# Moving GpSimd's state and cache work, one block's transposes and the last K tiles of a hybrid decoder step

## The chip, the cores and the metric

The kernel runs on the 8 cores of one Trainium2 chip. The cores don't exchange data: each has its own 64 prompt tokens (with up to 448 tokens before them recomputed where it needs them) and one sample sequence of 8 tokens, and each streams all the weights. The time is the device time of the slowest core, in microseconds. Before the change the median of 3 runs is 262.56 us (261.57 to 263.33).

## The reference, cut to what matters

One step of a one-layer hybrid decoder on a prompt of 512 tokens and 8 sample sequences of 8 tokens with 2048 cached positions each:

```python
h = rmsnorm(x, norm_attn)
proj = h @ w_in                      # 1024 -> q 384, kv 256, rope 32, z 512, conv 1024, dt 8
# A: latent attention, 8 heads, causal; the sample also sees its paged cache
s = (q_abs . c_kv + q_pe . k_pe) * scale;  p = softmax(mask(s));  o_lat = p . c_kv;  o_attn = o_lat . w_uv
# B: Mamba-2 mixer: causal conv of 4 taps + silu, chunked scan with decays, D skip,
#    gate silu(z), grouped rmsnorm
y = ssd(...) + d_skip * xs;  g = y * silu(z);  o_ssm = rmsnorm_groups(g) * ssm_norm
x = x + concat(o_attn, o_ssm) @ w_out
u = relu(rmsnorm(x, norm_mlp) @ w_up);  x = x + (u * u) @ w_down     # 1024 -> 4096 -> 1024
y = rmsnorm(x, norm_final)
```

Outputs are y, the new latents and rope keys, the new SSM states and the last three inputs of the convolution. Everything is float32; the kernel keeps that accuracy by splitting operands into a high part of type fp32r and a low part (the rest), and making three products: high by high, high by low, low by high.

## The kernel before

Each engine has its own program in the kernel, written out by hand in order, and they meet at semaphores. A wait holds back everything behind it on its engine.

**Head.** SyncE loads the first window block and x in four pieces. TensorE, which has nothing to do yet, makes seven warm-up products of `mean_d` by `pack` into a bank that is free (L1397); it waits for GpSimd's fills of both (L381, L382). ScalarE makes the high part of x (L509), VectorE the low part (L829), and TensorE's first product of the first tile (L1271) waits for that. The sum of squares of x follows inside the third window (L1290).

**Window.** Nine column blocks of the input projection that need all 520 tokens run through `window(g)` on TensorE (L1260), with high parts from ScalarE and low parts from VectorE. VectorE makes the convolution's taps, ScalarE the silu, and `to_tokens(n)` turns the n-th finished block from channels to tokens on TensorE (L1360, L1361); ScalarE copies the result out of the one bank pair that all of these use (L565, L566), so `to_tokens(n)` waits for the copy of block n-1 (`nat_evac`).

**Scores and scan.** `prompt_scores(i, a)` makes the scores of two heads in two K halves (L1485, L1488, L1491) and puts the eight products of a z block (L1371) between them. Before the third scores stand `to_tokens(4)` and `to_tokens(5)`. Then come the scan's products: the prior states (L1526), the read of the state (L1544, L1545), the fourth scores, the products within the chunk (L1555). GpSimd scales the prior tokens' values (L311, L440, L444), and then scales the two states `hp` and `h0` by their decays (L449), for which it waits for `gated`, the gate's product on VectorE (L1067). On VectorE the skip products (L1063) and the gate come after the fourth maximum; ScalarE's normalisation of the fourth probabilities (L637), the square of the gated values (L662), a table load (L663) and the root (L666) follow. VectorE adds the state sums (L1083). `mix_ready` is what VectorE signals after L1048, the product of the decays by C.B.

**Sequence.** The paged cache is gathered by GpSimd's two indirect loads. `turn(q)` turns two pages on TensorE (L1608), ScalarE and VectorE take turns at copying them out (L680, L1097), and `seq_scores(q)` makes the sample's scores (L1623, L1630), with the first output products put between them. ScalarE makes the high part of the cache (L648) and GpSimd the low part, `ckvL` (L456), eight instructions of two pages each. GpSimd waits for `o_ready` 4, the last of the mixer's outputs on VectorE (L1104), before it starts, and has the low part of one weight unit (`POOL_UNIT`, L462) behind them. VectorE makes `catL` (L1109) and the low parts of all other weight units, `low(j)` (L1089). For the softmax of the sample VectorE takes the maximum over the cache, puts it on a diagonal (`dgm`, L1128), and TensorE spreads it to all partitions (L1674). Then come the shift, the exponentials and the product with the cache (L1688 to L1694).

**Weight stream.** w_out, w_up and w_down are 72 units of 512 KB in 7 slots of two units. SyncE's load of a slot waits until TensorE is done with what was in it (`blocks_done`). ScalarE makes the high part of a unit (L498), VectorE the low part (L1089), and TensorE makes six products of 512 columns (L1343, L1344, L1347). In the up part the squared activations are turned by `hidden_turned` (L1750), one 128-column piece behind each of four product groups.

**Tail.** `down(k, n)` makes K tile k of the down projection for column half n. For k below `LAST` = 28 both halves follow each other; for the last four tiles the first half comes for all four, then the second half in two quarters of 256 columns, into banks of their own (L1791 to L1793). VectorE adds the residual in the order in which the parts end (L1168), ScalarE squares them (L779), and the last norm follows (L783, L1239, L1241, L1243).

Of the kernel before, what the change touches and what calls it, by code (L numbers as in the profile page):

```python
# [82 lines left out]
POOL_UNIT = 3  # L83
LAST = 28

# [16 lines left out]
def build(nc, win_d, str_d, x_d, xo_d, xt_d, gf_d, kv_d, kr_d, pt_d, sub_d, h0_d, sc_d, wuq_d, wuk_d, wuv_d, vec_d, con_d,  # L102
# [4 lines left out]
    with ctx:  # L107
# [25 lines left out]
        def sem(name):  # L133
            if name not in made:
                made[name] = ctx.enter_context(nc.semaphore(name))
            return made[name]
# [236 lines left out]
        def _(pool):  # L373
# [7 lines left out]
            pool.memset(mean_d[:], 1.0 / D).then_inc(sem("filled"), 1)  # L381
            pool.memset(pack[:], 0.0).then_inc(sem("filled"), 1)  # L382
            for i in range(2):
# [9 lines left out]

            pool.wait_ge(sem("filled"), 4)

# [49 lines left out]

            pool.wait_ge(sem("gated"), 1)
            for b, h_ in enumerate((hp, h0)):
# [3 lines left out]

            pool.wait_ge(sem("o_ready"), 4)
            for q in range(NPG // 2):
# [7 lines left out]
            s, b, _ = unit(POOL_UNIT)  # L461
# [329 lines left out]
        def _(dve):  # L791
# [24 lines left out]
            def square_added(k):  # L816
# [5 lines left out]
                else:  # L822
                    link(m)

            first_low(0)
            dve.wait_ge(sem("vec_arrived"), 16)
# [48 lines left out]
            dve.wait_ge(sem("con_arrived"), 32)  # L875
            dve.wait_ge(sem("filled"), 2)
            link(dve.tensor_tensor(acs[DT, :], acs[DT, :], dw1[DT, :], ALU.add))
# [17 lines left out]
            def fill(n):  # L895

                g = W_B + n
                A, p_ = pair[W_PAIR[g]], pad[n % 2]
                dve.wait_ge(sem("gemm_done"), g + 1)
                if n >= 2:  # L900

                    dve.wait_ge(sem("conv_done"), n - 1)
                    dve.wait_ge(sem("cn_copied"), 2 * (n - 1))
                else:
                    dve.wait_ge(sem("filled"), 4)
                dve.tensor_tensor(p_[:, 3:3 + HALF], A[:, 0, 0:HALF], rx[:, 0:HALF], ALU.mult)
                dve.tensor_tensor(p_[:, 6 + TP:PADW], A[:, 1, TP - HALF:HALF], rx[:, TP:T], ALU.mult)
                m = dve.tensor_tensor(p_[:, 3 + HALF:3 + TP], A[:, 1, 0:TP - HALF], rx[:, HALF:TP], ALU.mult)
                m.then_inc(sem("pad_filled"), 1)
# [63 lines left out]
            dve.wait_ge(sem("qr_ready"), 1)  # L973
            dve.wait_ge(sem("filled"), 8)
            for a in range(4):
# [271 lines left out]
        def _(pe):  # L1247
# [30 lines left out]
            def window(g):  # L1278
# [7 lines left out]
                for k in range(KT):  # L1286
                    if g == 2 and k == 5:

                        pe.wait_ge(sem("squares_added"), 1)
                        pe.matmul(bank(4), mean_d[:], sqx[:, 0, 0:TP], start=True, stop=True)  # L1290
                        pe.matmul(bank(2)[:, HALF:HALF + TS], mean_d[:], sqx[:, 0, TP:T], start=True, stop=True
                                  ).then_inc(sem("x_summed"), 1)
                    if g == 4 and k == 1:

                        pe.wait_ge(sem("squares_added"), 2)
                        pe.wait_ge(sem("filled"), 6)
                        for h in range(2):
                            m = pe.matmul(pair[3][:, h, 0:HALF], mean_g[:], sqk[:, 0, h * HALF:(h + 1) * HALF],
                                          start=True, stop=True)
                        m.then_inc(sem("kv_summed"), 1)  # L1300
                        pe.wait_ge(sem("q_squared"), 3)
                        for i in range(3):
                            m = pe.matmul(bank(4)[:, 0:NO], mean_q[:], sqq[:, i, :], start=i == 0, stop=i == 2)
                        m.then_inc(sem("q_summed"), 1)
                    window_tile(g, k)
                    if g == 8 and 2 <= k < 6:
                        absorb_part(k - 2)
                    if g == 8 and k >= 4:
                        if k == 4:
                            evacuated_window(7)  # L1310
                        z_product(0, 2 * (k - 4))
                        z_product(0, 2 * (k - 4) + 1)
# [81 lines left out]

            pe.wait_ge(sem("filled"), 2)
            for _ in range(7):
                pe.matmul(bank(7), mean_d[:], pack[:, 0:512], start=True, stop=True)  # L1397
# [79 lines left out]

            def prompt_scores(i, a=None):

# [3 lines left out]
                for k in range(2):  # L1483
# [8 lines left out]
                    if a is not None:  # L1492
                        z_product(a, 3 * k + 2)

                pe.matmul(bk, q3[:, 2 * OWN * i:2 * OWN * i + 2 * OWN], kr3[:], start=False, stop=True).then_inc(sem("p_mm"), 1)
# [9 lines left out]
            to_tokens(4)  # L1505
            to_tokens(5)
            prompt_scores(2, 3)

# [191 lines left out]
            pe.wait_ge(sem("olat_act"), 3)  # L1700
            pe.wait_ge(sem("filled"), 9)
            for k in range(2):
# [51 lines left out]
            for u in range(32):  # L1754
# [6 lines left out]
                for n in range(2):  # L1761
# [3 lines left out]
                    if u == 1 and n == 0:  # L1765
                        residual_turned(1)
                    if m_ >= 2 and i >= 2:
                        hidden_turned(m_ - 1, 2 * (i - 2) + n)
                    if m_ == 2 and i == 1:
# [157 lines left out]
```

## Time and profile before

| what | value |
|---|---|
| median of 3 runs | 262.56 us (261.57 to 263.33) |
| the profiled execution's own time | 262.96 us |
| its span, slowest core (core 7) | 260.9 us |
| spans of the 8 cores | 255.7 to 260.9 us |
| TensorE busy | 245.5 us (94%), 1554 matmul records |
| VectorE busy | 206.5 us (79%) |
| ScalarE busy | 164.5 us (63%) |
| GpSimd busy | 40.0 us (15%) |
| chain of waits by engine | PE 59%, DVE 18%, DMA 14%, ACT 4%, issue 2% |
| read from HBM | 55.55 MB, 216 GB/s over the span |

The span runs from the first to the last instruction of the slowest core; the time of the same execution is 2.0 us more. PE is TensorE, DVE VectorE, ACT ScalarE and POOL GpSimd. A float32 product is recorded as two matmuls, an fp32r product as one. Matmuls are pipelined, and their recorded durations overlap, so starts are better to read than ends.

### The profile page before, as it was taken

How to read it: one execution, taken by the hardware profiler on the slowest of the kernel's cores; microseconds unless marked ns; L12 is line 12 of the kernel's file. 1: busy time of each engine (PE TensorE's matmuls, PEld its weight loads, DVE VectorE, ACT ScalarE, POOL GpSimd, SP SyncE). 2: the span in 40 equal slices, each digit the busy share in tenths (PEclk: the TensorE clock that was granted, in tenths of full speed). 3: DMA queues.
4: the chain of work that ended last, by engine and by line, in shares of the span. 5: the costliest groups of instructions: out<-in, count | busy, mean ns of one | idle time of the engine just before them, and what ended most of it. 6: DMA issues, size and time to landing. Idle time of an engine off the chain costs nothing.

```text
span 260.9 us, 4049 instructions; the slowest of 8 cores (255.7 to 260.9 us)
## 1 busy us (share of the span) xinstructions
PE 245.5 (94%) x1554; PEld 190.2 (73%) x1554; DVE 206.5 (79%) x308; ACT 164.5 (63%) x252; POOL 40.0 (15%) x62
## 2 busy tenths in 40 slices
PE   7599999999999998999999999999999999999791
PEld 3299999999999987877887766656666656665460
DVE  0397579999999395757986887999999889877783
ACT  2596286824353354679963866698788778665742
POOL 3005003210100034113896000000000000000000
PEclk9889999999999999999999999999999999999997
DMA  5989994851300089992056034999999999999601
GB/s 103 291 301 284 279 329 173 281 166 59 117 0 3 0 255 308 305 368 102 0 189 215 0 94 132 335 299 306 334 355 340 330 353 339 339 345 335 286 0 45
DMA packets 10533, 56.74 MB, mean 217 GB/s; under 512 B 2122, under 2 KB 2122, under 8 KB 5074
## 3 DMA queue, kind: packets, MB, share of 16 engines
q1 hardware_dynamic: 9142, 52.72, 60.5%
q0 software_dynamic: 224, 2.36, 2.9%
q10 hardware_dynamic: 1148, 1.41, 2.0%
q8 instruction: 12, 0.20, 0.3%
q14 instruction: 7, 0.06, 0.1%
HBM read 55.55 MB, written 0.93 MB: 216 GB/s over the span
## 4 chain that ended last, share of the span: by engine, by line
PE 59%; DVE 18%; DMA 14%; ACT 4%; issue 2%; SPq 0%; ACTq 0%; DVEq 0%
PE pair L1260 11%; DMA slot<-in_str 11%; PE pair L1343 7%; PE pair L1347 7%; PE pair L1344 7%; DVE low L1089 5%; DMA xw<-in_x 3%; PE pair L1322 3%; PE pair L1371 2%; PE pair L1526 1%; DVE wlo L813 1%; DVE rk L929 1%; ACT uhi L498 1%; DVE cacc L891 1%; PE pair L1360 1%
## 5 line engine op out<-in xcount | busy, mean ns | idle before, releaser
L1089 DVE TENSOR_TENSOR low<-slot,uhi 128x1024 fp32r<-128x1024 f32 x71 | 88.0, 1271 | 9.6 <-ACT uhi L498 9.1
L498 ACT ACTIVATE uhi<-slot 128x1024 fp32r<-128x1024 f32 x72 | 73.0, 1051 | 19.4 <-DMA slot<-in_str 17.7
L1260 PE MATMUL pair<-xh,whi 128*128 128x260 f32 x128 | 37.2, 290 | 0.0
L1260 PE MATMUL pair<-xh,wlo 128*128 128x260 f32 x128 | 36.1, 282 | 0.0
L1260 PE MATMUL pair<-xl,whi 128*128 128x260 f32 x128 | 36.1, 282 | 0.0
L1343 PE MATMUL pair<-uhi,xg2H 128*72 128x512 f32 x64 | 26.1, 408 | 0.0
L1343 PE MATMUL pair<-uhi,hidH 128*72 128x512 f32 x60 | 24.1, 401 | 2.0 <-DVE low L1089 2.0
L1347 PE MATMUL pair<-uhi,xg2L 128*72 128x512 f32 x64 | 25.3, 395 | 0.0
L1344 PE MATMUL pair<-low,xg2H 128*72 128x512 f32 x64 | 25.2, 393 | 0.0
L1260 PEld LDWEIGHTS pair<-xh,whi 128*128 128x128 f32 x128 | 24.1, 188 | 0.1
L1260 PEld LDWEIGHTS pair<-xl,whi 128*128 128x128 f32 x128 | 24.1, 188 | 0.0
L1260 PEld LDWEIGHTS pair<-xh,wlo 128*128 128x128 f32 x128 | 24.1, 188 | 0.0
L1347 PE MATMUL pair<-uhi,hidL 128*72 128x512 f32 x60 | 23.6, 394 | 0.0
L1344 PE MATMUL pair<-low,hidH 128*72 128x512 f32 x60 | 23.6, 393 | 0.0
L1343 PEld LDWEIGHTS pair<-uhi,hidH 128*72 128x72 f32 x60 | 8.5, 142 | 9.1 <-DVE low L1089 4.3
L456 POOL TENSOR_TENSOR ckvL<-ckv,ckvH 128x512 fp32r<-128x512 f32 x8 | 13.1, 1677 | 4.9 <-DVE cat L1104 4.9
L1347 PEld LDWEIGHTS pair<-uhi,xg2L 128*72 128x72 f32 x64 | 9.0, 141 | 5.8
L1343 PEld LDWEIGHTS pair<-uhi,xg2H 128*72 128x72 f32 x64 | 9.2, 143 | 5.4
L1347 PEld LDWEIGHTS pair<-uhi,hidL 128*72 128x72 f32 x60 | 8.5, 142 | 5.4
L1344 PEld LDWEIGHTS pair<-low,hidH 128*72 128x72 f32 x60 | 8.5, 142 | 4.5
L1344 PEld LDWEIGHTS pair<-low,xg2H 128*72 128x72 f32 x64 | 9.1, 143 | 3.5
L1371 PEld LDWEIGHTS pair<-xg,slot 128*128 128x128 f32 x64 | 10.8, 190 | 1.1
(352 smaller groups left out, 513.8 us busy)
## 6 DMA issues: line engine op xcount, KB each, us to landing
slot<-in_str SPq DMA_DIRECT2D x40, 1024.0 KB, 12.7
wraw<-in_win SPq DMA_DIRECT2D x8, 512.0 KB, 7.4
xw<-in_x SPq DMA_DIRECT2D x4, 520.0 KB, 10.5
wuq<-in_wuq SPq DMA_DIRECT2D x1, 1152.0 KB, 13.8
con<-in_con SPq DMA_DIRECT2D x1, 524.0 KB
wuk<-in_wuk SPq DMA_DIRECT2D x1, 512.0 KB, 9.8
wuv<-in_wuv SPq DMA_DIRECT2D x1, 512.0 KB, 4.4
slot<-in_str SPq DMA_DIRECT2D x1, 512.0 KB, 13.8
```

The lines of the kernel that those rows point to most:

```text
L456: pool.tensor_tensor(ckvL[:, 2 * q:2 * q + 2, :], ckv[:, 2 * q:2 * q + 2, :], ckvH[q][:].bitcast(f32), ALU.subtract).then_inc(sem("ckv_spl ...
L498: act.activation(uhi[high_buffer(j)][:], slots[s][:, b, :, :].rearrange("p k n -> p (k n)"), ACT.Copy).then_inc(sem("hi_ready"), 1)
L813: dve.tensor_tensor(wlo[g % 3][:], wraw[g % 3][:], whi[g % 3][:].bitcast(f32), ALU.subtract).then_inc(sem("w_split"), 1)
L891: link(dve.scalar_tensor_tensor(q_[:, 0:w], p_[:, k:k + w], wk[k], q_[:, 0:w], ALU.mult, ALU.add))
L929: link(dve.reciprocal(rk[:], rk[:]))
L1089: dve.tensor_tensor(lows[s][:, b, :], slots[s][:, b, :, :].rearrange("p k n -> p (k n)"), uhi[high_buffer(j)][:].bitcast(f32), ALU.subtrac ...
L1260: m = pe.matmul(pair[u][:, h, 0:HALF], a[g % 3][:, k, :], b[:, k, h * HALF:(h + 1) * HALF], start=k == 0 and q == 0, stop=k == KT - 1 and ...
L1322: m = pe.matmul(out, slots[s][:, b % 2, k, :], rhs(k), start=start and n == 0, stop=stop and n == KT - 1)
L1343: pe.matmul(out, aH, wH, start=start, stop=False)
L1344: pe.matmul(out, aH, wL, start=False, stop=False)
L1347: m = pe.matmul(out, aL, wH, start=False, stop=stop)
L1371: m = pe.matmul(bank(0)[:, NO * a:NO * a + NO], slots[s][:, b % 2, k, :], xg[:, k, 3:NC_OWN], start=k == 0, stop=k == KT - 1)
```

## The change

The third scores take `to_tokens(5)` between their two K halves. `LAST` goes from 28 to 30, so two K tiles instead of four are made by column parts. GpSimd's scaling of the states waits for `mix_ready` instead of `gated`, and its cache work waits for the first `low` of VectorE instead of the mixer's last output. The zero fill of `pack` moves from GpSimd to the start of VectorE's program, with a semaphore of its own, and the counts of `filled` go down by one. There are eight warm-up products instead of seven. The hidden transposes of pieces 0 to 3 stand behind product groups (2,1), (3,0), (3,1), (3,1) instead of (2,0), (2,1), (3,0), (3,1).

```diff
-LAST = 28
+LAST = 30
...
             pool.memset(mean_d[:], 1.0 / D).then_inc(sem("filled"), 1)
-            pool.memset(pack[:], 0.0).then_inc(sem("filled"), 1)
...
-            pool.wait_ge(sem("gated"), 1)
+            pool.wait_ge(sem("mix_ready"), 1)
             for b, h_ in enumerate((hp, h0)):
...
-            pool.wait_ge(sem("o_ready"), 4)
+            pool.wait_ge(sem("lo_dve"), 1)
             for q in range(NPG // 2):
...
+            dve.memset(pack[:], 0.0).then_inc(sem("pack_cleared"), 1)
             first_low(0)
...
-            pe.wait_ge(sem("filled"), 2)
-            for _ in range(7):
+            pe.wait_ge(sem("filled"), 1)
+            pe.wait_ge(sem("pack_cleared"), 1)
+            for _ in range(8):
                 pe.matmul(bank(7), mean_d[:], pack[:, 0:512], start=True, stop=True)
...
-            def prompt_scores(i, a=None):
+            def prompt_scores(i, a=None, turned=None):
...
                     if a is not None:
                         z_product(a, 3 * k + 2)
+                    if turned is not None and k == 0:
+                        to_tokens(turned)
...
             to_tokens(4)
-            to_tokens(5)
-            prompt_scores(2, 3)
+            prompt_scores(2, 3, 5)
...
-                    if m_ >= 2 and i >= 2:
-                        hidden_turned(m_ - 1, 2 * (i - 2) + n)
+                    if m_ >= 2 and (i, n) == (2, 1):
+                        hidden_turned(m_ - 1, 0)
+                    if m_ >= 2 and i == 3:
+                        hidden_turned(m_ - 1, 1 + n)
+                        if n == 1:
+                            hidden_turned(m_ - 1, 3)
```

## Rows read from the trace of the kernel before

**Rows 1.** Timeline of TensorE, core 7, head: start, duration, engine, line, operation, [idle before].

```profile
1.47 7.91 PE L1397 MATMUL pair<-pack,mean_d 128*128 128x512 f32 x14 [1.47 <-POOL pack L382]
12.14 0.56 PE L1271 MATMUL pair<-xh,whi 128*128 128x260 f32 x1 [2.76 <-DVE xl L829]
...
26.66 1.02 PE L1290 MATMUL pair<-sqx,mean_d 128*128 128x512 f32 x2
```

**Rows 2.** Timeline of TensorE on core 0, the same stretch.

```profile
11.19 0.36 PE L1271 MATMUL pair<-xh,whi 128*128 128x260 f32 x1 [0.91 <-DVE xl L829]
...
25.05 1.02 PE L1290 MATMUL pair<-sqx,mean_d 128*128 128x512 f32 x2
```

**Rows 3.** Stretch of core 7: length, PE busy (records), granted clock, DMA share, GB/s.

```profile
12.10:15.10 3.00, 2.96 (x14) 0.51 0.99 294
```

**Rows 4.** Timeline of TensorE, core 7, sixth block's transposes and third scores.

```profile
101.13 0.62 PE L1360 MATMUL pair<-con,xc 128*112 128x128 f32 x4 [0.94 <-ACT xnat L566]
...
101.61 0.48 PE L1485 MATMUL pair<-cTH,qabsH 128*128 128x512 f32 x1
...
102.99 0.48 PE L1485 MATMUL pair<-cTH,qabsH 128*128 128x512 f32 x1
```

**Rows 5.** Timelines of GpSimd, VectorE and ScalarE, core 7, 115 to 120 us.

```profile
115.27 1.04 POOL L444 TENSOR_TENSOR xnat<-xnat,pn 72x512 f32<-72x512 f32 x1 [10.07 <-PE pair L1555]
118.07 1.05 POOL L449 TENSOR_TENSOR hp<-hp,se 128x512 f32<-128x512 f32 x1 [1.77 <-DVE xc L1067]
...
116.53 0.91 DVE L1063 SCALAR_TENSOR_TENSOR xc<-xc,vec,ysm 128x72 f32<-128x72 f32 x4
...
117.67 0.72 ACT L637 ACTIVATE Pm<-Pm,small 128x512 f32<-128x512 f32 x1 [0.23 <-DVE small L991]
```

**Rows 6.** Timelines of GpSimd, ScalarE and VectorE, core 7, 125 to 142 us.

```profile
125.08 1.27 POOL L456 TENSOR_TENSOR ckvL<-ckv,ckvH 128x512 fp32r<-128x512 f32 x1 [4.95 <-DVE cat L1104]
...
125.38 1.04 ACT L498 ACTIVATE uhi<-slot 128x1024 fp32r<-128x1024 f32 x1
...
125.64 1.02 DVE L1109 TENSOR_TENSOR catL<-cat,catH 128x288 fp32r<-128x288 f32 x1
126.31 1.49 POOL L456 TENSOR_TENSOR ckvL<-ckv,ckvH 128x512 fp32r<-128x512 f32 x1
126.59 2.30 DVE L1089 TENSOR_TENSOR low<-slot,uhi 128x1024 fp32r<-128x1024 f32 x1
...
138.17 3.38 POOL L462 TENSOR_TENSOR low<-slot,uhi 128x1024 fp32r<-128x1024 f32 x1
```

**Rows 7.** Timelines of GpSimd and VectorE, core 7, at 93.5 us.

```profile
93.59 0.49 POOL L404 COPY cn<-pad 128x3 f32<-128x3 f32 x1
94.02 0.18 POOL L405 COPY cn<-pad 128x3 f32<-128x3 f32 x1
...
93.49 0.55 DVE L889 TENSOR_SCALAR cacc<-pad,vec 128x523 f32<-128x523 f32 x1
```

**Rows 8.** Timelines of TensorE and VectorE, core 7, sample scores and maximum.

```profile
129.63 0.67 PE L1623 MATMUL pair<-qpb,KRr 128*128 128x256 f32 x2 [0.59 <-DVE CTr L1097]
...
141.88 0.25 DVE L1128 TENSOR_SCALAR dgm<-con,small 64x64 f32<-64x64 f32 x1
```

**Rows 9.** Stretch (as rows 3) and timeline of TensorE, core 7, in the stream.

```profile
230.00:240.00 10.00, 10.00 (x44) 1.00 1.00 343
...
175.37 0.28 PE L1750 MATMUL pair<-con,us 72*128 72x72 f32 x1 [0.40 <-DVE us L1214]
...
244.10 0.45 PE L1343 MATMUL pair<-uhi,hidH 128*72 128x512 f32 x1 [1.60 <-DVE low L1089]
```

**Rows 10.** Timelines of TensorE and VectorE, core 7, tail.

```profile
254.83 0.28 PE L1793 MATMUL pair<-uhi,hidL 128*72 128x256 f32 x1
...
254.80 0.15 DVE L1235 TENSOR_TENSOR small<-small 72x1 f32<-72x1 f32 x1 [0.58 <-ACT sq L779]
...
255.15 0.48 DVE L1168 SCALAR_TENSOR_TENSOR xt<-pair,small,xt 72x256 f32<-72x256 f32 x1
```

More of the change, by code:

```diff
@@ L392, in _ @@
             pool.tensor_tensor(ids[:, 3:4], ids[:, 2:3], ids[:, 1:2], ALU.add).then_inc(sem("rows_ready"), 1)
-            pool.wait_ge(sem("filled"), 4)
+            pool.wait_ge(sem("filled"), 3)
             def pad_state(n):
@@ L875, in _ @@
             dve.wait_ge(sem("con_arrived"), 32)
-            dve.wait_ge(sem("filled"), 2)
             link(dve.tensor_tensor(acs[DT, :], acs[DT, :], dw1[DT, :], ALU.add))
@@ L904, in fill @@
                 else:
-                    dve.wait_ge(sem("filled"), 4)
+                    dve.wait_ge(sem("filled"), 3)
                 dve.tensor_tensor(p_[:, 3:3 + HALF], A[:, 0, 0:HALF], rx[:, 0:HALF], ALU.mult)
@@ L973, in _ @@
             dve.wait_ge(sem("qr_ready"), 1)
-            dve.wait_ge(sem("filled"), 8)
+            dve.wait_ge(sem("filled"), 7)
             for a in range(4):
@@ L1295, in window @@
                         pe.wait_ge(sem("squares_added"), 2)
-                        pe.wait_ge(sem("filled"), 6)
+                        pe.wait_ge(sem("filled"), 5)
                         for h in range(2):
@@ L1700, in _ @@
             pe.wait_ge(sem("olat_act"), 3)
-            pe.wait_ge(sem("filled"), 9)
+            pe.wait_ge(sem("filled"), 8)
             for k in range(2):
```

## The prediction

> **What bounds the kernel now.** I read the spans of the cores first, then the chain of waits, then the timeline of each engine around every changed place, and at last the stretches of the weight stream. The profiled core is the slowest, and the time is its time. Its first own product starts at 12.14, after 2.76 us without work behind the seven warm-up products [rows 1]; on core 0 the same wait is 0.91 us [rows 2]. Behind the long one the granted clock is 0.51 for three microseconds, that is 1.2 GHz instead of 2.4 [rows 3]. Up to the weight stream the chain then runs through TensorE with short hand-overs to VectorE and ScalarE. In the stream the DMA engines are full: 1.00 busy and 343 GB/s between 230 and 240 us [rows 9]. TensorE is hardly quicker than they are, and at 244.10 it has waited 1.60 us for a unit that came late [rows 9]. So what is won before the stream starts it earlier and is kept; what TensorE wins inside the stream is mostly not.
>
> **Head: an eighth warm-up product, the zero fill of pack on VectorE.** Seven products, 14 records, last 7.91 us [rows 1], so one more costs at most 1.13, their mean. It ends by 10.5, still 1.6 us before the first real product at 12.14, whose releaser is VectorE's split of x; it hides in that wait. The wait shrinks from 2.76 to 1.6-1.9 us. Core 0 waited 0.91 and kept its clock; I take it that core 7 keeps it now. The price of the half clock: from first real product to the sum of squares core 7 takes 26.66 - 12.14 = 14.52, core 0 25.05 - 11.19 = 13.86 [rows 1, 2], so **-0.65**. Bounds: 0 (the fall still comes, or the slowest core of another run had none) and -1.5 (14 records, each at half speed, all on the path). The fill is no longer GpSimd's; VectorE has nothing to do before its first split, and TensorE's start, 1.47 now, moves by a few tenths inside the same wait: 0. GpSimd's later fills start half a microsecond earlier, for nobody.
>
> **Sixth block's transposes among the third scores.** TensorE stood 0.94 us for ScalarE's copy of the fifth block (101.13) [rows 4]. Afterwards the first half of the third scores runs in that time: 102.99 - 101.61 = 1.38 us of work, more than the wait. So **-0.94**. Behind it the sixth block is copied 0.45 later (1.38 - 0.94), and the scaling on GpSimd and the exponentials follow by as much; the wait for GpSimd's scaling comes after the scores, and the second normalisation, needed behind TensorE's state products, has just enough room. If either is late, up to 0.45 is lost again. Bounds -0.94 and -0.49.
>
> **GpSimd's state scaling waits for the mixing matrix, not for the gate.** Now it starts at 118.07, when the gate is done [rows 5]. The mixing matrix is ready long before, so it will start right behind the scaling at 115.27-116.31. VectorE's four skip products (xc, ysm, both in SBUF) are issued at 116.53 and end at 117.44 [rows 5]. What happens when both engines want such operands is seen at 125 us [rows 6]: catL, issued 125.64, ends 0.3 behind GpSimd's tile (126.35); GpSimd's next one, issued 126.31, takes 1.49 instead of 1.27; low, issued 126.59, takes 2.30, ending 1.1 behind that tile. They take turns, one whole instruction each. So the first skip product waits to 117.35 (116.3 + 1.05) and ends near 117.5; GpSimd, waiting by then, takes the second state, to near 118.45; the other three end near 119.05, not 117.44: **+1.6**. It is on the path: ScalarE's last normalisation waited for VectorE (117.67), and square, table load, root and the cache tiles' transposes follow it [rows 5]. What is won, the state sums on VectorE, hides: the next thing VectorE does waits for ScalarE anyway. Bounds: 0 (such narrow instructions don't wait) and +1.8.
> The Trainium skill, page "SBUF — State Buffer", section "Who interferes with whom", says that a VectorE instruction with two SBUF inputs contends with a GpSimd instruction that reads SBUF, and that the later of the two blocks fully. The rows above agree for wide tiles; for ones of 72 columns no row here shows it.
>
> **GpSimd's cache tiles wait for the first low.** This frees catL (it waited from 125.64 to 126.3) and the first low (1.1). Low then starts when ScalarE's high part is there (125.38 + 1.04) [rows 6] and ends near 127.65; VectorE's copy after it is no longer late, and TensorE's 0.59 at 129.63 [rows 8] goes: **-0.59**. But GpSimd now starts at 127.7, not 125.08. Eight tiles at 1.23 are 9.9; three turns of low in between at 1.0-1.1 are 3.1; its own low, 3.38 with one such turn [rows 6], is about 2.4: it ends near 143.1, where it ended at 141.55. VectorE's diagonal product (128x64 identity by a column, 0.25 us, issued 141.88) [rows 8] was just behind that end. It will be issued at 141.3, in the middle of GpSimd's 2.4 us, and TensorE's spread of the maximum, the shift, the exponentials and the probabilities hang on it. That a tensor_scalar from SBUF to SBUF shares the path: GpSimd's 128x3 copy took 0.49 beside one, ending as it ended, and 0.18 alone [rows 7]. Done near 143.3 instead of 142.13, it turns the -0.59 into **+1.0**, net of it. Bounds for this part: -0.59 (not blocked) and +1.2. GpSimd's low is used only behind sixteen cache tiles on TensorE, and stays covered.
> The same section of the Trainium skill lists tensor_scalar among the instructions that can take the shared pair; without it, by the rule for two inputs alone, the diagonal product would pass and this part would stay at its lower bound.
>
> **Hidden transposes moved by a product.** One wait of 0.40 us, at 175.37 [rows 9], is filled by the next product. It lies in the stream, where the DMA engines set the pace: 0 (bounds 0 and -0.4).
>
> **Last K tiles by column parts: two instead of four.** TensorE's last product starts at 254.83 [rows 10]. With 12 quarter products fewer behind the last low, and two half tiles moved into waits for lows, it ends about 1.1 us sooner. But VectorE waits at 254.80, 0.58 us, for ScalarE's squares of the first quarter, and only behind its two small sums comes the last quarter, at 255.15 [rows 10]. That chain starts at the first half's residual, which now comes after six product groups instead of four and their waits, 0.2 later; the quarter's square then follows without a wait. I get **-0.15**; bounds +0.2 and -1.1.
>
> **Sum.** -0.65 - 0.94 + 1.6 + 1.0 - 0.15 = +0.86, on the profiled 262.96 (span 260.9, 2.0 around it): 263.8. The median shown is 0.4 lower, 262.56, so I say **263.4**. One per cent, 2.6 us, is about what a measurement of this kernel tells from no change.
>
> **Rivals.**
> *A, the forecast, both blocks:* 263.4. Chance 0.43.
> *B, the diagonal product passes,* or GpSimd is between two tiles: -0.65 - 0.94 + 1.6 - 0.59 - 0.15 = -0.73, 261.8. For it: it has one SBUF tensor and only 64 columns. 0.18.
> *C, the skip products pass,* the diagonal product doesn't: -0.65 - 0.94 + 1.0 - 0.15 = -0.74, 261.8. For it: four short instructions follow one another closely, and may all get their turn at once. 0.12.
> *D, neither blocks:* -2.33, 260.2; with the tail's bound 259.3. Against it: rows 6. 0.15.
> *E, slower: the clock falls in a new gap.* A makes two gaps on TensorE, near 119 and 142 us, of about 1.6 us each. Should one grow to the 2.76 us behind which it fell [rows 1], three microseconds at half speed on the path cost 1.5: 264.9, and 266.4 for both. 0.09.
> *F, the change gives nothing at the head,* because the slowest core of the timed runs had kept its clock, or because its x is early and the eighth product stands in front of its first tile: A without -0.65 is 264.1, and 264.9 with 0.85 of the product on top. 0.03.
>
> Range: from D to the lower price of E, **260.0 to 264.9**; it leaves out D with its best tail and E with both falls. Faster by over 1% (under 259.9) needs D and a good tail: 0.10. Slower by over 1% (over 265.2): most of E, with both falls or with F on top: 0.07. Within: 0.83.
>
> **What would show it.** Head: no stretch of clock 0.5 on any core before 20 us. Scores: no wait of TensorE between the fifth block's and the third scores, and a start of the state products 0.9 nearer to the second scores. State: the four skip products span 2.5 us instead of 0.9, with GpSimd's two scalings beside them; if they span 0.9, C or D. Cache: first low 1.2 us, and the diagonal product's duration: 0.25 is B or D, near 2 is A. Tail: from TensorE's last product to the end of the span it is 6.8 us instead of 5.8 (260.9 - 255.1). The forecast is wrong if VectorE and GpSimd don't take turns on narrow tiles, or if the order of turns lets the diagonal product in before GpSimd's low.

## The result, and the profile after

The changed kernel takes **264.91 us** (median of 5 runs, 264.37 to 265.66), the kernel before 262.37 in the same series: a ratio of **1.0103**, 95% interval 1.0067 to 1.0139. It is slower by about 2.7 us. The forecast was 263.4 with a range to 264.9; the range was missed at its top, by 0.01 us. Ratios, here and below, are worked out from fast runs alone (the few in which some cores ran much slower are left out) and need not be the quotients of the medians beside them.

The profiled run of after took 265.66, with a span of 263.6 on its slowest core, core 1. First the head of its page: span, then busy tenths of TensorE and its granted clock in 40 slices of 6.6 us.

```profile
span 263.6 us, 4043 instructions; the slowest of 8 cores (258.0 to 263.6 us)
...
PE   7799999999999999979996999999999989999890
...
PEclk9999999999999999995999799999999999999997
```

Lines of after's kernel are numbered a little differently: its L1062 is L1063 of the kernel before, its L1609 is L1608. The kernel before had a clock under 9 only at its head and at its end. Here the head is clean, but the 19th slice (from 118.6 us) shows a clock of 5 and the 23rd (from 145.0) one of 7, and just ahead of them stand the two slices of the middle in which TensorE is not full. These are the places of the two moved GpSimd steps. To see what each costs, I read on every core when TensorE starts its first product of each kind, before and after. Two columns compare the slowest cores, 7 and 1, the last gives the difference of the medians over all eight. The sample scores are read at their first product with `qabsD`.

```
from - to (first product of its kind)            core 7     core 1    change    median of 8
                                                 before     after
start - first own product                         12.14      11.97     -0.17      +0.75
- sum of squares                                  14.52      13.85     -0.67      -0.44
- first scores                                    64.08      64.10     +0.02       0.00
- products with the prior states                  15.64      14.48     -1.16      -1.16
- state sums' products                            10.26      10.34     +0.08      +0.09
- group sums   (waits for the normalised product)  2.91       4.86     +1.95      +1.94
- turns of the cache tiles                         0.85       1.61     +0.76      +0.76
- sample scores                                    2.69       3.44     +0.75      +0.74
- latent products                                 15.86      14.73     -1.13      -1.12
- spread of the maximum (waits for the diagonal)   3.23       5.12     +1.89      +1.89
- products with the cache tiles                    3.53       4.78     +1.25      +1.27
- w_out, and on to the first hidden transposes    27.45      27.39     -0.06      -0.09
- end of the last product                         81.95      80.27     -1.68      -1.24
- end of the span                                  5.82       6.68     +0.86      +0.86
```

The column of core 7 begins with a fall of the clock [rows 3], which the median core of before did not have. Medians of stretches don't add up: the median core comes to its sum of squares at 24.80 in after and 24.97 in before, 0.2 earlier. Three places show a loss: the three lines from the group sums on, +3.46 on core 1 against core 7, the two lines at the maximum, +3.14, and the end, +0.86. **The first loss, near 118 us.** VectorE and GpSimd of after, core 1: start, duration, engine, line, operation.

```profile
114.54 0.29 DVE L1062 SCALAR_TENSOR_TENSOR xc<-xc,vec,ysm 128x72 f32<-128x72 f32 x1
114.65 1.09 POOL L448 TENSOR_TENSOR hp<-hp,se 128x512 f32<-128x512 f32 x1
114.75 1.08 DVE L1062 SCALAR_TENSOR_TENSOR xc<-xc,vec,ysm 128x72 f32<-128x72 f32 x1
115.70 1.04 POOL L448 TENSOR_TENSOR h<-h,se 128x512 f32<-128x512 f32 x1
115.76 1.08 DVE L1062 SCALAR_TENSOR_TENSOR xc<-xc,vec,ysm 128x72 f32<-128x72 f32 x1
116.76 0.28 DVE L1062 SCALAR_TENSOR_TENSOR xc<-xc,vec,ysm 128x72 f32<-128x72 f32 x1
```

The four skip products span 2.5 us, where they took 0.91 [rows 5]. The second ends just behind GpSimd's first state (115.74), the third just behind its second (116.74). The first had begun 0.11 before GpSimd's instruction and took its 0.29. Now TensorE, first of core 1, then of core 0, the only core whose clock stayed whole here:

```profile
118.05 1.76 PE L1534 MATMUL pair<-con,Pm 128*128 128x128 f32 x7 [1.12 <-ACT Pm L636]
119.60 1.82 PE L1591 MATMUL pair<-z,mean_g 128*128 128x72 f32 x8
121.21 0.42 PE L1609 MATMUL pair<-con,ckr 128*128 128x128 f32 x1
```

```profile
116.49 0.98 PE L1534 MATMUL pair<-con,Pm 128*128 128x128 f32 x7 [1.12 <-ACT Pm L636]
...
118.16 0.60 PE L1609 MATMUL pair<-con,ckr 128*128 128x128 f32 x4
```

The wait is the same, 1.12 us. Behind it the seven turns take 1.76 on core 1 and 0.98 on core 0, and the turns of the cache tiles come 3.16 after them there and 1.67 here. The stretches say why (core 1: length, PE busy and records, granted clock, DMA share, GB/s):

```profile
113.00:117.40 4.40, 3.69 (x25) 1.00 0.98 378
...
117.60:124.20 6.60, 6.15 (x28) 0.50 0.10 40
...
124.50:140.00 15.50, 15.50 (x119) 1.00 0.33 112
...
144.90:148.20 3.30, 3.30 (x9) 0.50 0.00 0
```

For 6.6 us and more TensorE was granted 1.2 instead of 2.4 GHz (6.8 us in all); so it was on seven of eight cores. **The second loss, near 144 us**, core 1, GpSimd, VectorE and TensorE:

```profile
142.05 2.35 POOL L461 TENSOR_TENSOR low<-slot,uhi 128x1024 fp32r<-128x1024 f32 x1
142.31 2.14 DVE L1127 TENSOR_SCALAR dgm<-con,small 64x64 f32<-64x64 f32 x1
...
144.50 0.43 PE L1675 MATMUL pair<-dgm,ones 64*128 64x64 f32 x2 [1.99 <-DVE dgm L1127]
...
145.45 0.63 PE L1661 MATMUL pair<-PTmH,c_tokL 128*128 128x512 f32 x1
...
148.59 0.39 PE L1660 MATMUL pair<-PTmH,c_tokH 128*128 128x512 f32 x1
```

The diagonal product, 0.25 us in [rows 8], lasts 2.14 and ends with GpSimd's low (144.40). TensorE waits 1.99 (1.82 to 1.99 on the eight cores), and behind that wait its clock is halved again, for 3.4 us, on all eight cores: the latent products take 0.63 each instead of 0.39.
The Trainium skill, page "SBUF — State Buffer", section "Who interferes with whom", says of GpSimd and of a VectorE instruction that takes the ports they share that whichever issues first gets them for its whole instruction, and that the other blocks fully. The rows above agree where GpSimd was first, with 2.14 us for a 64x64 tensor_scalar. Where VectorE was 0.11 ahead, the first skip product passed in 0.29, and GpSimd's instruction took 1.09 where its next one took 1.04, so how far VectorE held up GpSimd can hardly be read here.

The other places, core 1: the first own product; the sixth block's transposes, now behind a first chunk of scores; the tail on TensorE and VectorE.

```profile
11.97 0.36 PE L1270 MATMUL pair<-xh,whi 128*128 128x260 f32 x1 [1.65 <-DVE xl L829]
...
100.36 0.34 PE L1370 MATMUL pair<-xg,slot 128*128 128x72 f32 x2
100.53 0.60 PE L1359 MATMUL pair<-con,xc 128*112 128x128 f32 x4
...
256.66 0.28 PE L1798 MATMUL pair<-uhi,hidL 128*72 128x256 f32 x1
```

```profile
257.59 0.16 DVE L1234 TENSOR_TENSOR small<-small 72x1 f32<-72x1 f32 x1 [0.79 <-ACT sq L778]
...
257.85 0.47 DVE L1167 SCALAR_TENSOR_TENSOR xt<-pair,small,xt 72x256 f32<-72x256 f32 x1
```

The wait at the head is 1.65 instead of 2.76 [rows 1]; the 0.94 of [rows 4] is gone; and at the end VectorE, which waits 0.79 for a square (0.58 in [rows 10]), comes to the last quarter 1.19 behind TensorE's last product instead of 0.32. What TensorE gains there is in part waited away behind it.

### The profile page after: what moved, and what is told of

Its sections match the earlier page's. It is cut to its first block, busy times and chain, and to the rows that moved or that the text cites. A ratio compares the mean times of both kernels' runs of the same rounds, so it can differ in the third digit from the quotient of the medians.

```text
span 263.6 us, 4043 instructions; the slowest of 8 cores (258.0 to 263.6 us)
## 1 busy us (share of the span) xinstructions
PE 248.1 (94%) x1550; PEld 192.5 (73%) x1550; DVE 208.3 (79%) x309; ACT 164.6 (62%) x252; POOL 38.8 (15%) x61
## 4 chain that ended last, share of the span: by engine, by line
PE 66%; DMA 14%; DVE 13%; ACT 2%; issue 2%; SPq 0%; DVEq 0%; ACTq 0%
PE pair L1259 11%; DMA slot<-in_str 11%; PE pair L1342 8%; PE pair L1346 8%; PE pair L1343 8%; DMA xw<-in_x 3%; PE pair L1321 3%; PE pair L1370 2%; PE pair L1631 2%; PE pair L1609 2%; PE pair L1527 1%; DVE low L1088 1%; DVE wlo L812 1%; DVE rk L928 1%; DVE cacc L890 1%
## 5 line engine op out<-in xcount | busy, mean ns | idle before, releaser
L1088 DVE TENSOR_TENSOR low<-slot,uhi 128x1024 fp32r<-128x1024 f32 x71 | 86.7, 1253 | 10.0 <-ACT uhi L497 9.6
L1342 PE MATMUL pair<-uhi,hidH 128*72 128x512 f32 x62 | 24.7, 399 | 0.9 <-DVE low L1088 0.9
L1346 PE MATMUL pair<-uhi,hidL 128*72 128x512 f32 x62 | 24.4, 393 | 0.0
L1343 PE MATMUL pair<-low,hidH 128*72 128x512 f32 x62 | 24.3, 392 | 0.0
```

What stands on the lines that cost most here:

```text
L1088: dve.tensor_tensor(lows[s][:, b, :], slots[s][:, b, :, :].rearrange("p k n -> p (k n)"), uhi[high_buffer(j)][:].bitcast(f32), ALU.subtrac ...
L1342: pe.matmul(out, aH, wH, start=start, stop=False)
L1343: pe.matmul(out, aH, wL, start=False, stop=False)
L1346: m = pe.matmul(out, aL, wH, start=False, stop=stop)
```

## The experiments

**The theories.** *T1*: both moves of GpSimd's work make VectorE wait (as in rival A), and TensorE's clock falls behind the new waits of TensorE (as in rival E, at shorter waits than it named). *T2*: the waits alone cost it, with the clock falling on its own or for another part of the change. *T3*: another part (scores, head, tail, hidden transposes) costs it. Every ratio is to the kernel before of the same series; the last two columns count the cores whose granted clock was 0.5 near 118 us (between some 115 and 124) and near 143 us (between some 139 and 148).

```
kernel                                             us    before    ratio   95% interval     118  143
before                                         262.37                                         0    0
after                                          264.91    262.37   1.0103   1.0067-1.0139      7    8
after, state wait back                         261.56    261.06   0.9994   0.9961-1.0027      1    7
after, cache wait back                         262.18    261.06   1.0023   0.9998-1.0048      8    0
after, both waits back                         259.35    261.06   0.9908   0.9881-0.9935      3    0
after, TensorE kept busy in the two waits      262.02    261.06   1.0021   1.0002-1.0041      3    0
before, state wait moved                       263.75    261.64   1.0081   1.0054-1.0108      5    0
before, cache wait moved                       262.73    261.64   1.0068   1.0037-1.0100      0    3
before, scores changed                         259.92    261.64   0.9949   0.9927-0.9972      1    0
before, head changed                           261.32    261.74   0.9987   0.9960-1.0014      0    0
before, LAST = 30                              261.59    261.74   0.9985   0.9947-1.0022      0    0
after, state wait back, low behind diagonal    258.51    261.64   0.9904   0.9867-0.9942      0    0
the same, LAST = 28                            260.05    261.74   0.9930   0.9902-0.9959      1    0
after, state wait back, low behind exponentials 259.23   262.19   0.9889   0.9850-0.9928      0    0
```

**Undoing the two waits, one by one and together.** Each is one line of GpSimd's program.

```diff
-            pool.wait_ge(sem("mix_ready"), 1)
+            pool.wait_ge(sem("gated"), 1)
```

> The changed kernel with GpSimd's state scaling waiting for the gate again. Theory: VectorE's skip products lost 1.5 us to taking turns with GpSimd, and the clock fell behind the gap on TensorE, 1.9 more; both go: 3.4 us under the changed kernel, about 261.5, no stretch of clock 0.5 near 120 us, four skip products in 0.9 us, the second stretch (142 to 148 us) still there. Rival 1, the clock falls for another reason (the moved transposes, the earlier start): the skip products take 0.9 but the stretch stays, 263.4. Rival 2, the loss is in the stream or the tail: 264.9 unchanged.

```diff
-            pool.wait_ge(sem("lo_dve"), 1)
+            pool.wait_ge(sem("o_ready"), 4)
```

> The changed kernel with GpSimd's cache work waiting for the mixer's output again. Theory: the diagonal product (2.14 us) no longer stands behind GpSimd's low, 0.25 us; TensorE's wait of 2 us and the half clock behind it (1.3) go, and 1.1 us of what the later start had won is given back: 2 us less, about 262.9; no clock 0.5 between 140 and 150 us, the one near 120 stays. Rival 1, the clock falls for another reason: the stretch stays, 264.2. Rival 2, the loss is in the stream or the tail: 264.9.

> The changed kernel with both GpSimd waits as before; it keeps the transposes among the third scores, two K tiles by column parts, the eight warm-up products and the moved hidden transposes. Theory: the two waits are all of the loss, so the rest is a gain of 0.65 to 1.2 each from head and scores and some of the tail: 259.5 to 260.5, clock 1.00 from 20 us to the tail. Rival 2: the rest has lost in the stream or the tail, 262 to 265.

Measured: 0.9994, 1.0023 and 0.9908. Against after's 1.0103, undoing the state wait gives 1.1%, undoing the cache wait 0.8%, both together 2.0%: they add up, some 5 us in all, and what is left of the change makes the kernel faster by 0.9% (0.7% by the two medians). T3 falls. The groups of the skip products (count | busy us, mean ns | idle before), of after and with the state wait back, and of the diagonal product with the cache wait back:

```profile
L1062 DVE SCALAR_TENSOR_TENSOR xc<-xc,vec,ysm 128x72 f32<-128x72 f32 x4 | 2.5, 683 | 0.0
```

```profile
L1062 DVE SCALAR_TENSOR_TENSOR xc<-xc,vec,ysm 128x72 f32<-128x72 f32 x4 | 0.9, 290 | 0.0
```

```profile
L1127 DVE TENSOR_SCALAR dgm<-con,small 64x64 f32<-64x64 f32 x1 | 0.2, 246 | 0.0
```

Each wait also carries its own fall of the clock: with the state wait back it falls near 118 on one core instead of seven, with the cache wait back near 143 on none instead of eight. But with both back it still falls near 118 on three cores, which was not expected, with no new wait there. TensorE of core 2 of that kernel, which from 103 us on had waited no longer than 0.25 us at once, and its stretch behind:

```profile
113.01 2.18 PE L1578 MATMUL pair<-xnat,bnat 64*128 64x256 f32 x8 [0.24 <-POOL xnat L443]
115.12 1.75 PE L1534 MATMUL pair<-con,Pm 128*128 128x128 f32 x7
...
115.10:118.50 3.40, 3.40 (x18) 0.51 0.00 0
```

A wait makes the fall the rule there, but it is not the only thing that counts. In the table, the kernels without the moved state wait show a fall near 118 on 6 of 48 cores where they hold the moved transposes of the scores, and on none of 32 where they don't. So the scores may have a share in the first fall; no run isolates it.

**Keeping TensorE busy inside the waits.** This takes away what the clock adds and leaves VectorE's waits as they are: dummy products into an unused bank, whose results nobody reads, ahead of the last seven turns and ahead of the spread of the maximum.

```diff
+            pe.matmul(bank(6), mean_d[:], con[:, 0:512], start=True, stop=True)
             pe.wait_ge(sem("p_norm"), 4)
...
+            for _ in range(2):
+                pe.matmul(bank(6), mean_d[:], con[:, 0:512], start=True, stop=True)
             pe.wait_ge(sem("sdiag_ready"), 1)
```

> The changed kernel with TensorE kept at work in its two gaps by products nobody reads: one fp32 product of 128x512 before it waits for the last normalisation, two before it waits for the diagonal; the waits of VectorE for GpSimd stay as they are. Theory (the clock falls because of the gaps): no stretch of 0.5 in 110 to 150 us, diagonal product still 2.1 us, skip products still 2.5 us, 1.9 + 1.3 = 3.2 us less than the changed kernel, about 261.7. Rival 1 (the clock falls for another reason): the stretches stay and so does 264.9.

Measured 1.0021 against after's 1.0103, 0.8% or 2.1 us. VectorE still waits as long (core 5: skip products 2.5 us, diagonal product 2.1), and TensorE of core 5 now comes to the second wait with work done in it:

```profile
140.82 1.02 PE L1676 MATMUL pair<-con,mean_d 128*128 128x512 f32 x2
...
142.06 0.43 PE L1678 MATMUL pair<-dgm,ones 64*128 64x64 f32 x2 [0.23 <-DVE dgm L1127]
```

On core 1 the spread starts at 141.25 here and at 144.50 in after. The stretch from 0.40 us behind it, as long as the one of after above, has 14 records in place of 9, at the whole clock:

```profile
141.65:144.95 3.30, 3.17 (x14) 1.00 0.00 0
```

The second fall is gone on all eight cores. The first is gone on four of seven, and lasts 3.4 us instead of 6.8 on the three that are left, as many as fall with no new wait at all. So the second fall belongs to TensorE's standing still in the wait, and not to VectorE's waiting; for the first that is shown in part. T2 falls for the second; for the first it is not wholly excluded. Some 2.1 us of after's loss are the clock by the times (the two intervals leave 1.1 to 3.2); the medians of the cores' spans differ by 2.7 (261.7 and 259.0). What is left, +0.2% or 0.5 us, is near the +0.86 that the prediction had without the clock.

**The two moves alone, put into the kernel before**, and the scores alone (their diffs are those of the change).

> The kernel before with one part of the change: GpSimd's state scaling waits for the mixing matrix. Theory: the skip products wait for GpSimd (2.5 us instead of 0.9), TensorE's gap grows by 1.1 to 1.5, and the clock falls behind it on most cores for up to 1.9 more: 1.5 to 3.4 slower than before. Rival (the loss needs the other parts too, such as the earlier scores): the skip products wait, but within 0.5 us of before.

> The kernel before with one part of the change: GpSimd's cache work waits for the first low. Theory: sample scores 1.1 us sooner, then the diagonal product 2.1 us instead of 0.25 (TensorE 1.9 later) and 3.4 us of half clock behind that gap (1.3): 2 us slower than before. Rival (the diagonal product was blocked only because other parts had shifted it): it takes 0.25, and the kernel is 0.6 to 1.1 faster.

> The kernel before with one part of the change: the sixth block's transposes between the K halves of the third scores. Theory: TensorE's 0.94 us wait goes and 1.16 us is won from the first scores to the prior states, all of it kept: 1.0 to 1.2 faster, no new wait. Rival (given back by the later copy of the block or in the stream): 0 to 0.5 faster.

Measured 1.0081, 1.0068 and 0.9949, each with an interval clear of one: +2.1, +1.8 and -1.3 us. In the kernel before the two moves make the clock fall on fewer cores than in after, five and three. The cache move shows best how thin the line is. TensorE of core 3, where it fell, and of core 1, where it did not, and the stretch behind the wait of each:

```profile
142.22 0.43 PE L1674 MATMUL pair<-dgm,ones 64*128 64x64 f32 x2 [1.99 <-DVE dgm L1128]
...
143.80:147.00 3.20, 3.20 (x9) 0.50 0.00 0
```

```profile
140.60 0.43 PE L1674 MATMUL pair<-dgm,ones 64*128 64x64 f32 x2 [1.95 <-DVE dgm L1128]
...
140.00:145.00 5.00, 4.24 (x21) 1.00 0.09 38
```

The same wait to 0.04 us, and one core is halved while the other is not. Of the other six, core 5 fell behind 1.95 us and core 6 did not behind 1.99. From the spread to the cache tiles it is 4.78 on the first and 3.53 on the second: **1.25 us is the price of one such fall.** No length of a wait decides it.

**Head and tail.** First they were run with the hidden transposes alone, and with a variant of the kernel below.

> The kernel before with the head of the change alone: eight warm-up products and the zero fill of pack on VectorE. Theory: the core whose x comes latest no longer falls to half clock before 15 us; the slowest core and so the time are 0.5 to 0.9 less. Rival (eighth product in front of the first tile, or the latest core not decisive): within 0.3 of before.

> The kernel before with two K tiles by column parts instead of four. Theory from the changed kernel's trace: TensorE ends 1.2 us sooner and the end follows 0.86 later behind it, so 0.3 to 0.4 faster; the prediction's own sum had 0.15. Rival (VectorE's order gives all of it back): 0.

> The kernel before with only the hidden transposes moved by one product. Theory: TensorE's wait of 0.4 us near 175 us goes, but the weight stream sets the pace: within 0.2 of before. Rival (TensorE is what bounds most cores): 0.4 faster.

> The kernel with state scaling behind the gate and GpSimd's low behind the diagonal product, but with four K tiles by column parts as before. Against the same kernel with two (258.5): 0.3 to 0.4 slower if the column parts are worth what the theory says in a stream that is 3 us earlier; equal if they are worth nothing.

These four gave 267.89, 268.15, 268.14 and 265.91, but the kernel before took 267.6 beside them instead of 262, so nothing is drawn from them. Three were run again.

```diff
-            for _ in range(7):
+            pe.wait_ge(sem("pack_cleared"), 1)
+            for _ in range(8):
...
-LAST = 28
+LAST = 30
```

> The kernel before with the head of the change alone: eight warm-up products and the zero fill of pack on VectorE. Theory: the core whose x comes latest no longer falls to half clock before 15 us, and the slowest core and so the time are 0.5 to 0.9 less. Rival (eighth product in front of the first tile, or the latest core not decisive): within 0.3 of before.

> The kernel before with two K tiles by column parts instead of four. Theory from the changed kernel's trace: TensorE ends 1.2 us sooner and the end follows 0.86 later behind it, so 0.3 to 0.4 faster; the prediction's own sum had 0.15. Rival (VectorE's order gives all of it back): 0.

Both are within their intervals of no change (0.9987 and 0.9985). What the head does is seen in the traces instead. The wait ahead of the first own product was 2.76 us in [rows 1] and 1.65 in after; in the kernel with the changed head alone (core 6, its slowest) it is 0.34:

```profile
11.35 0.36 PE L1270 MATMUL pair<-xh,whi 128*128 128x260 f32 x1 [0.34 <-DVE xl L829]
```

Of the 40 cores of the five profiled kernels with seven warm-up products, five show the halved clock at the head; of the 72 of nine kernels with eight, none. So the eighth product seems to do its work on the latest core alone: the sum of squares starts there at 26.4 (mean of the five kernels, 25.7 to 26.8) with seven, at 25.6 (nine kernels, 25.4 to 26.2) with eight, while on the median core it is 24.6 with both.

**A version that keeps what was good.** The state wait goes back, the cache tiles stay early, and GpSimd's own low waits until VectorE has made the diagonal product; in a second form, until the exponentials are split.

```diff
-            pool.wait_ge(sem("mix_ready"), 1)
+            pool.wait_ge(sem("gated"), 1)
...
+            pool.wait_ge(sem("sdiag_ready"), 1)      # second form: sem("att_split"), 8
             pool.tensor_tensor(low, slot, uhi, ALU.subtract)
```

> The changed kernel with the state scaling waiting for the gate, and with one wait added: GpSimd makes its low only when VectorE has made the diagonal product. The cache work still waits for the first low. Theory: the diagonal product takes 0.25, the 1.1 us that the later cache work wins in the sample's scores is kept, no clock 0.5 near 143 us: 3 us under the changed kernel with only the state scaling back (261.6), about 258.3, and 1.1 under the one with both waits back (259.35). Rival (the diagonal is slow for another reason than GpSimd's low, or GpSimd's low is then late for TensorE): 259.5 to 261.6.

> The kernel with state scaling behind the gate and GpSimd's low behind the diagonal product, but with four K tiles by column parts as before. Against the same kernel with two (258.5): 0.3 to 0.4 slower if the column parts are worth what the theory says in a stream that is 3 us earlier; equal if they are worth nothing.

> As c_diag, but GpSimd's low waits until VectorE has made both low parts of the sample's probabilities, not only the diagonal product. In c_diag the 8x64 shift of the sequence's own scores (two SBUF inputs) took 1.23 us beside GpSimd's low, where it takes 0.20 otherwise, and from diagonal to cache products it was 3.82 us instead of 3.53. Theory (turns of whole instructions, narrow ones too): it takes 0.20, 3.53 us from diagonal to cache, 0.3 less than c_diag in the trace, time 258.2 where before is 261.6. Rival (GpSimd's low is then late for TensorE's product of unit 3): a new wait of TensorE behind the cache products, 0.5 or more slower than c_diag.

Measured 0.9904, 0.9930 and **0.9889**: all faster than the kernel before, the last 259.23 against 262.19. That beats both kernels. VectorE and GpSimd of the first form (core 6), then of the second (core 3):

```profile
138.89 0.25 DVE L1128 TENSOR_SCALAR dgm<-con,small 64x64 f32<-64x64 f32 x1
139.28 2.40 POOL L462 TENSOR_TENSOR low<-slot,uhi 128x1024 fp32r<-128x1024 f32 x1 [0.63 <-DVE dgm L1128]
140.53 1.23 DVE L1133 TENSOR_TENSOR pS<-snew,mxs 8x64 f32<-8x64 f32 x1
```

```profile
140.51 0.20 DVE L1133 TENSOR_TENSOR pS<-snew,mxs 8x64 f32<-8x64 f32 x1
...
143.98 2.41 POOL L462 TENSOR_TENSOR low<-slot,uhi 128x1024 fp32r<-128x1024 f32 x1 [5.32 <-DVE pHL L1139]
145.85 0.61 DVE L1144 TENSOR_TENSOR psm<-psm,pS 8x64 f32<-8x64 f32 x1
```

Behind the diagonal product, the low catches the shift instead, an 8x64 instruction: 1.23 us against 0.20. Later, it catches only a sum that takes 0.61. The spread reaches the cache products in 3.82 in the first form and 3.53 in the second. On TensorE the clock falls near 118 and 143 on none of the 16 cores of these two kernels. The intervals of the two forms overlap, so which is better is not shown; the 0.3 us that the second was expected to add is there up to the cache products, but 0.13 of it is lost again up to the first hidden transposes (27.61 against 27.48 on the median core). `LAST` = 28 instead of 30 leaves 0.9930 against 0.9904: a tail worth up to 0.7 us, again with intervals that overlap.

## Why the prediction was wrong, step by step

**Where it failed: rival E's deciding point.** The prediction had both mechanisms, the two waits of VectorE and a clock that falls in a new gap of TensorE. But it let the clock fall only "should one grow to the 2.76 us" of [rows 1], and gave that 0.09. In the runs it fell behind a wait of 1.12 us on seven cores of eight and behind one of 1.8 to 2.0 on all eight. I had one long wait with a fall and one of 0.91 without, and read a length out of them; so the forecast's sum held nothing for the clock, where the runs show 3.0 us. What counts besides the length stays open: behind the same waits some cores fell and others did not, and near 118 some fell without a new wait. Rival E's mechanism was the right one, joined to A. Of the size: E gave 1.5 us for a fall of three microseconds; the second fall cost 1.25. The first lasts 6.8 us, not three, and costs, core 1 against core 0, (4.86 + 1.61 + 3.44) - (4.13 + 0.85 + 2.97) = 1.96. Of that 0.2 comes back in the stretch to the latent products (14.73 on core 1, 14.93 on core 0), which leaves 3.0 for both, more than the whole result. E's own price for both falls, 266.4, would have been 1.5 too high: head, scores and tail gained 0.2, 0.2 and 0.7 more on the slowest core than their terms, and the rest lies in the two waits and in the median of before. That the result stands at E's 264.9, its price for one fall, is luck, as there were two.

- **State scaling, +1.6 predicted.** Group sums to sample scores cost +3.45 on core 1; without the clock (core 0 of after: 7.95 against 6.45) **+1.5**. The step holds, the order of turns did not: the first product passed, the second and third waited, the fourth was free.
- **Cache tiles, +1.0 predicted.** The stretch before the latent products is 0.93 shorter on core 0 and in the kernels without a fall ahead of it (1.13 behind one): **-0.93** instead of -0.59. The diagonal product costs +1.89: **+0.96** net. Both sides were larger than I said; the net holds, by luck in part. The recorded times don't give it either: 143.3 less 142.13 is +1.2, not the +1.0 that went into the sum. Rivals B, C and D fall: neither passes.
- **Scores, -0.94 predicted: -1.16** in every trace, -1.3 timed (0.9949). The term was read from the idle time of 0.94 in [rows 4]. The last product ahead of it in the kernel before, core 7, is this:

```profile
99.92 0.27 PE L1361 MATMUL pair<-con,xc 128*72 128x128 f32 x1
```

From its start to the next one, 101.13, it is 1.21, and in close order such products start 0.11 apart (four from 100.53 to 100.97 in the row of after above and the one that follows it): 1.1 was lost, not 0.94. Of the 0.45 that might have gone again, nothing did.
- **Head, -0.65 predicted.** No core of after shows a fall at its head, as said, and the stretch to the sum of squares is 0.67 shorter on core 1 than on core 7. Where the slowest core is the one that had fallen, the whole -0.65 is there (26.4 to 25.6 above); timed alone it gave -0.4, with an interval that holds zero.
- **Hidden transposes, 0.** Alone not measured in comparable runs. The kernel with both waits back holds them: the head's -0.4, the scores' -1.2 and the tail's -0.4 make -2.0, and it measured 0.9908, -2.4 (-1.7 by the medians), with three cores' clocks fallen. From the first hidden transposes to the end of the last product the median cores of the five kernels with `LAST` = 28 and the old places take 80.2 to 80.7 us, and of the one with the new places 80.5. So no gain is seen, and one of some tenths is not excluded.
- **Tail, -0.15 predicted.** TensorE ends 1.24 earlier, in the median, and 0.86 is given back behind it: **-0.4**, and -0.4 timed (0.9985, no change excluded). VectorE's chain bounds the end, as said; the 6.68 us from TensorE's last product to the end stand against 6.8 predicted.
- **The sum.** On the median core: head -0.2, scores -1.2, state +1.5, cache +1.0, tail -0.4 make +0.7; with 3.0 for the clock +3.7, and the medians of the spans differ by 3.6 (261.7 against 258.1). The slowest core shows +2.7, as core 7 of before had lost 0.7 more at its head, and 0.4 more up to its last product. Without the clock the terms stand near the forecast of +0.86, and so does the time of the kernel with the filled waits: 1.0021, +0.5 us.

## What to carry to other kernels

Before moving GpSimd's work forward, lay its whole instructions over VectorE's short ones: any that starts beside a long GpSimd instruction can last until that ends, so it is better to make GpSimd's long instruction wait behind VectorE's chain (here, with the state wait back, one wait at the low turned 0.9994 into 0.9904 or 0.9889) than to start it early. And price a new wait of TensorE with its clock: not by comparing its length with one wait that did or didn't do it, but by one run with filler products in the wait. Here that took back some 2.1 of 2.7 us with VectorE's waits as they were.

## What the runs showed of the hardware that I had not expected

- TensorE's clock fell to 1.2 GHz behind a wait of 1.12 us on seven cores, and not on the eighth with the same wait; behind 1.95 us, and behind 1.99, it fell on some cores of one kernel and not on others. Near 118 us it also fell on three cores of the kernel with both waits back, where the longest wait since 103 us was 0.25. One such fall costs 1.25 us in the stretch of the latent products, and 1.96 where it lasts 6.8 us.
- A 64x64 tensor_scalar of VectorE, with one tensor from SBUF and SBUF as its goal, was held from 142.31 to 144.45 by GpSimd's instruction that had begun at 142.05. So were ones of 72 columns (1.08 for 0.29) and of 8x64 (1.23 for 0.20). Each was held until GpSimd's instruction ended, however small it was.
- Among four such products, one after the other, the first was 0.11 ahead of GpSimd and passed, and two were held. So a tenth of a microsecond can decide which of a row of short instructions pays.
